# Fourier units on the TensorE, each done as two halves in two successive attention steps

**Trace summary.** The page is one execution under the profiler, slowest core; times in us unless marked ns, Lnnn a source line. Parts: engine busy times, 40 slices in busy tenths (PEclk is TensorE's granted clock), DMA queues, the critical chain, the costliest instruction groups (busy, mean ns, idle before and its releaser), DMA issues. The chain is left out here.

```text
span 2323.0 us, 49561 instructions; the slowest of 8 cores (2309.8 to 2323.0 us)
## 1 busy us (share of the span) xinstructions
PE 2256.8 (97%) x19960; PEld 1582.6 (68%) x19960; DVE 1361.2 (59%) x2141; ACT 1521.1 (65%) x1894; POOL 334.3 (14%) x334
## 2 busy tenths in 40 slices
PE   6999989999999999999998999999999999999998
PEld 3444567777777777777774866758585766758584
DVE  5875245555555555555543766758485766758483
ACT  5443589999999999999995534425252534435252
POOL 2000000000000000000000222313131222313131
PEclk9999999999999999999999999999999999999999
DMA  8654352333333111432313534334253434334241
GB/s 184 149 144 114 65 49 40 45 47 49 45 49 49 42 40 40 87 65 56 65 42 99 202 101 154 114 122 158 71 183 95 159 109 146 123 123 160 64 167 43
DMA packets 197602, 224.23 MB, mean 97 GB/s; under 512 B 131152, under 2 KB 156368, under 8 KB 195920
## 3 DMA queue, kind: packets, MB, share of 16 engines
q1 hardware_dynamic: 146320, 197.46, 28.7%
q0 software_dynamic: 51056, 23.60, 8.7%
HBM read 199.78 MB, written 48.76 MB: 107 GB/s over the span
## 5 line engine op out<-in xcount | busy, mean ns | idle before, releaser
L777 ACT ACTIVATE Eb<-p 128x1024 bf16<-128x1024 f32 x1024 | 966.2, 1038 | 16.8 <-PE p L684 8.7
L709 PEld LDWEIGHTS p<-VA,Eb 128*128 128x128 bf16 x8192 | 546.7, 98 | 222.4 <-issue 4.1
L709 PE MATMUL p<-VA,Eb 128*128 128x129 bf16 x8192 | 637.2, 221 | 2.1 <-issue 1.8
L1095 PE MATMUL p<-mixT,wup 128*128 128x257 bf16 x5632 | 627.7, 275 | 9.0 <-DMA wup<-wup_s 4.4
L1095 PEld LDWEIGHTS p<-mixT,wup 128*128 128x128 bf16 x5632 | 553.7, 98 | 83.5 <-issue 11.5
L1125 ACT ACTIVATE tgv<-p,wcv 128x512 f32<-128x512 f32 x352 | 273.4, 777 | 252.7 <-PE p L1095 252.7
L1178 DVE SCALAR_TENSOR_TENSOR tgv<-p,wcv,tgv 128x512 f32<-128x512 f32 x352 | 264.0, 750 | 91.3 <-ACT tgv L1125 91.2
L1068 PE MATMUL p<-Wdn,aT 128*128 128x512 bf16 x1408 | 308.5, 379 | 0.0
L1039 POOL TENSOR_TENSOR aT<-tgv 128x512 bf16<-128x512 f32 x176 | 223.8, 1271 | 421.7 <-DVE tgv L1179 421.7
L1179 DVE SCALAR_TENSOR_TENSOR tgv<-p,wcv,tgv 128x512 f32<-128x512 f32 x352 | 264.2, 751 | 12.5
L1068 PEld LDWEIGHTS p<-Wdn,aT 128*128 128x128 bf16 x1408 | 137.8, 98 | 165.9
(11 more groups left out here) (174 smaller groups left out, 1835.0 us busy)
## 6 DMA issues: line engine op xcount, KB each, us to landing
wup<-wup_s SPq DMA_DIRECT2D x176, 512.0 KB, 3.8
xt<-x SPq DMA_DIRECT2D x32, 512.0 KB, 4.2
wup_s<-w_up POOLq DMA_DIRECT2D x16, 704.0 KB, 8.8
xA<-x SPq DMA_DIRECT2D x20, 512.0 KB, 4.3
y<-xA SPq DMA_DIRECT2D x20, 512.0 KB, 2.7
QB<-q_s SPq DMA_DIRECT2D x128, 64.0 KB, 2.3
y_s<-Yb SPq DMA_DIRECT2D x64, 128.0 KB, 1.9
xA<-y_s SPq DMA_DIRECT2D x16, 512.0 KB, 6.7
```

The lines of the kernel that those rows point to most:

```text
L709: ins = e.matmul(bank(n, g)[:, idx % 3 * 129:(idx % 3 + 1) * 129], lhsT=Eb[:, si % NE, c, j * 128:(j + 1) * 128], rhs=VA[:, kt, h, :], sta ...
L777: ins = e.activation(out=Eb[:, si % NE, :, :].rearrange("p c n -> p (c n)"), in_=ps[:, 0:1024], func=AF.Exp, scale=0.125)
L1095: ins = e.matmul(pp[:, 255 + half * 257:512 + half * 257], lhsT=wup[n % NW][:, gv, kc, :], rhs=mixF[:, kc * MP + col:kc * MP + col + 257], ...
```

**Timings so far.**

| | before |
|---|---|
| median of 3 runs | 2325.64 us |
| profiled execution, its own time | 2324.49 us |
| span of its slowest core (core 3) | 2323.0 us |
| spans of all cores | 2309.8 to 2323.0 us |
| mean granted TensorE clock, core 3 | 0.992 |
| TensorE matmuls busy | 2256.8 us (97%) |
| ScalarE busy | 1521.1 us (65%) |
| VectorE busy | 1361.2 us (59%) |
| first and last start of an attention exponential | 262.1 and 1243.9 us |

**Reference program.**

```python
z = rmsnorm(x, g_mix) @ w_in                      # q, k, v, u
s = q @ k.T / 8 - slope * abs(pos_q - pos_k)      # per head and per half c = 0, 1
a = softmax(s0) - lam * softmax(s1)
o_da = rmsnorm(a @ v, g_subln) * (1 - lambda_init)
f = fft2(u, axes=(positions, group channels), norm="ortho").real
o_ft = f @ w_ft                                   # per group
x = x + concat(o_da, o_ft) @ w_out
h = rmsnorm(x, g_ffn) @ w_up                      # then convolution, gate
x = x + (silu(gate) * val) @ w_down
y = rmsnorm(x, g_final)
```

**Change tried.** Each z, y and t unit becomes two pieces, the second one step after the first. A z piece is one of its two matmuls, a y piece one matmul of 256 columns where there was one of 512, a t piece four of the eight matmuls. The wait for the bank stands before the first piece, the signal to VectorE behind the second. The turn stays whole. In blocks 1 to 21 the unit starts move from 5, 9, 13, 16, 22, 26 to 4, 8, 12, 15, 21, 26; the starts of block 0 and of the t units stay.

```diff
-                        u = [(s0,) + transform_unit(6 * n - 2 + i) for i, s0 in enumerate((5, 9, 13, 16, 22, 26)) if 6 * n - 2 + i < 128]
+                        u = [(s0,) + transform_unit(6 * n - 2 + i) for i, s0 in enumerate((4, 8, 12, 15, 21, 26)) if 6 * n - 2 + i < 128]
...
+                PIECES = {"z": 2, "y": 2, "t": 2, "turn": 1}
...
-                    def step_z(n, u):
+                    def step_z(n, u, g):
                         p, half = divmod(u, 2)
-                        for g in range(2):
-                            ins = e.matmul(bank(n, 3)[:, g * 256:(g + 1) * 256], lhsT=mix[:, 4 + 2 * half + g, p * 128:(p + 1) * 128], rhs=G[:, 2 * half + g, :], start=(g == 0), stop=(g == 1))
-                        ins.then_inc(s_z, 1)
-
-                    def step_y(n, b):
-                        if b == 0:
+                        ins = e.matmul(bank(n, 3)[:, g * 256:(g + 1) * 256], lhsT=mix[:, 4 + 2 * half + g, p * 128:(p + 1) * 128], rhs=G[:, 2 * half + g, :], start=(g == 0), stop=(g == 1))
+                        if g == 1:
+                            ins.then_inc(s_z, 1)
+
+                    def step_y(n, b, half):
+                        if b == 0 and half == 0:
                             e.wait_ge(s_mbl, 32)
-                        e.matmul(bank(n, 3), lhsT=MB[:, b // 32, b % 32, :], rhs=Zb[b % 2][:], start=True, stop=True).then_inc(s_y, 1)
-
-                    def step_t(n, m):
+                        ins = e.matmul(bank(n, 3)[:, half * 256:(half + 1) * 256], lhsT=MB[:, b // 32, b % 32, :], rhs=Zb[b % 2][:, half * 256:(half + 1) * 256], start=(half == 0), stop=(half == 1))
+                        if half == 1:
+                            ins.then_inc(s_y, 1)
+
+                    def step_t(n, m, half):
                         q, g = divmod(m, 4)
-                        if g == 0:
+                        if g == 0 and half == 0:
                             e.wait_ge(s_y2[q % 2], 32 * (q // 2 + 1))
-                        for k in range(YC):
+                        for k in range(4 * half, 4 * half + 4):
                             ins = e.matmul(bank(n, 3)[:, k * 64:(k + 1) * 64], lhsT=Y2[:, q % 2, k, g * 128:(g + 1) * 128], rhs=T2[:], start=(k == 0), stop=(k == YC - 1))
-                        ins.then_inc(s_f, 1)
+                        if half == 1:
+                            ins.then_inc(s_f, 1)
...
                         for i, (s0, kind, u) in enumerate(uses[n]):
-                            if s0 == kt:
-                                if i >= 1:
+                            piece = kt - s0
+                            if 0 <= piece < PIECES[kind]:
+                                if piece == 0 and i >= 1:
                                     e.wait_ge(*use_evicted(*uses[n][i - 1][1:]))
-                                elif n >= 1:
+                                elif piece == 0 and n >= 1:
                                     e.wait_ge(s_oev, 3 * n)
                                 if kind == "z":
-                                    step_z(n, u)
+                                    step_z(n, u, piece)
                                 elif kind == "y":
-                                    step_y(n, u)
+                                    step_y(n, u, piece)
                                 elif kind == "t":
-                                    step_t(n, u)
+                                    step_t(n, u, piece)
```

**Predicted.** TensorE sets attention's pace: 28 x 0.89 + 4.0 + 7 x 0.22 = 30.5 us per six-unit block, against 29.4 us for exponentials. Gains of 0 to 3 us are given back by weight loads and boundaries: 2325 us, range 2319 to 2331.

**Effect.** The edit cost 0.58% of the run time.

The changed kernel takes 2338.95 us (median) against 2325.34 us for the kernel before. The ratio is 1.0058, with a 95% interval of 1.0045 to 1.0071; on 2325 us that is 10.5 to 16.5 us more. One of the six executions of each kernel, in which the cores of one die ran at a lower clock, is left out of the ratio; without it the medians are 2336.72 and 2325.04 us, 11.7 us apart.

A forecast was written before the change was run, and what follows sets the result against it.

The forecast's parts named there:

- nearly two steps: In attention, the room that unit starts moved by one step were said to leave for each eviction; no eviction time given.
- Cutting y in two: A y unit's 512-column matmul (0.22 us) made two: should cost nothing measurable beyond 64 weight loads.
- The place of a unit: In attention, said not to matter while the TensorE is busy without a break; no size given.
- spreading: Moving half of each unit one step on: perhaps 0 to 3 us to gain around unit-free stretches at block ends.
- The strongest case against: Each half pays 0.05 us at its boundary, 160 units lose 8 us, time 2334 us; chance of slower 0.09.

**Why the prediction was wrong.**

**The forecast was no change (2325 us, at most 2331); measured was 2339 us.** The step that failed is the sentence that starts moved by one step still leave nearly two steps for each eviction (VectorE's copy of a unit's result out of PSUM). It gave the room and never the need: no eviction of VectorE was priced. The main cause of the slowdown is that the TensorE now waits at fixed steps for VectorE to empty the one PSUM bank that all units share. On core 5, blocks 1 to 29, the pieces of units and the turns (the transposes of the last block's result) start 11.7 us late: 5.5 us at step 12, 3.9 us at step 15 and 2.3 us at the turn of the t blocks. (One turn in block 1 is not counted: it comes 0 to 6.0 us late from core to core, and 0 to 5.4 us in the kernel before.) Blocks 2 to 31 grew by 10.7 us on every core. With two of the four copies of a z eviction left out, and the TensorE's instructions unchanged, blocks 2 to 21 went from 618.8 to 609.7 us. With the units moved to where no piece meets an occupied bank (4, 8, 13, 17, 23, 27, the turn at 21), and every unit still in two halves, blocks 2 to 31 took 909.9 us against 911.0 in the kernel before: the loss was gone.

**Step 15: the halves end one step later, and the eviction needs more than what is left.** VectorE and TensorE of the changed kernel in block 14, core 5; a z unit's second half, its eviction, and the next z unit:

```profile
709.33 1.73 DVE L842 CAST Zb<-p 64x256 bf16<-64x256 f32 x4 [2.71 <-PE p L718]
```

```profile
708.88 0.27 PE L718 MATMUL p<-G,mixT 128*128 128x256 bf16 x1
...
710.31 0.62 PE L710 MATMUL p<-VA,Eb 128*128 128x129 bf16 x8
711.20 0.27 PE L718 MATMUL p<-G,mixT 128*128 128x256 bf16 x1 [0.27 <-DVE Zb L842]
```

The half starts at 708.88 us, four copies fill 709.33 to 711.06 us, and the next unit starts at 711.20 us: 2.32 us from start to start. The schedule offers the 0.11 us of the half itself and two plain steps of 0.89 us: the value matmuls of step 15 start at 710.31 us, and after their usual 0.46 us the unit could have started at 710.77 us. It is 0.43 us late. Ten blocks have z units at steps 12 and 15; the second is late by 0.44 us in eight of them and by 0.21 us in two. In the kernel before, the unit ended at step 13 and the next stood at step 16, one step (0.89 us) more room. Here the z unit that waits does not read what is being evicted; only the bank holds it up. The "nearly two steps" of the forecast were counted rightly, as 1.89 us, and are 0.43 us too few.

**Step 12: one step too early for VectorE's chain.** Here the halves have little part: with both halves in one step and the new starts kept, the y unit at step 12 came 5.0 us late in all, against 5.5 us. VectorE at the beginning of block 15 of the changed kernel, core 5:

```profile
734.41 1.63 DVE L120 TENSOR_SCALAR QB<-QBase,dq 64x512 bf16<-64x512 bf16 x4
735.97 0.68 DVE L821 TENSOR_TENSOR sq<-o_t,ssb 128x512 f32<-128x512 f32 x1
736.82 0.69 DVE L825 TENSOR_TENSOR on_t<-sq,gsub 128x512 bf16<-128x512 f32 x1 [0.17 <-DVE sq L821]
737.55 1.73 DVE L842 CAST Zb<-p 64x256 bf16<-64x256 f32 x4
```

```profile
738.30 0.62 PE L710 MATMUL p<-VA,Eb 128*128 128x129 bf16 x8
739.42 0.27 PE L725 MATMUL p<-Zb,mixT 128*128 128x256 bf16 x1 [0.50 <-DVE Zb L842]
```

The bias of the next block and the norm of the last stand in VectorE's queue before the second z eviction, and VectorE works almost without a break from 734.41 us to the end of that eviction at 739.28 us: the queue sets this time, not the step of the z unit. The y unit at step 12 could have started at 738.76 us and starts at 739.42, 0.66 us late; over the ten blocks in which it is late the delay goes from 0.27 to 0.79 us. In the kernel before, at step 13 of the same block and on the same core, it was in time:

```profile
730.97 1.73 DVE L837 CAST Zb<-p 64x256 bf16<-64x256 f32 x4
```

```profile
733.08 0.38 PE L724 MATMUL p<-Zb,mixT 128*128 128x512 bf16 x1
```

The eviction ended at 732.70 us and the unit started at 733.08, 0.38 us later, where a unit that waits starts 0.14 us after the eviction: it had 0.2 us to spare. With the new starts alone, both halves in one step, blocks 2 to 21 still took 615.0 us against 610.2 before; with the halves at the old starts they took 621.5 us. So the new starts cost 4.8 us by themselves, but they are better for halves than the old ones, where the turn at step 19 met an unfinished z eviction as well. The wait at step 12 is for more than the bank: by the program a y unit reads Zb, and half of the columns it reads are what this eviction writes. A second bank alone would not have let a whole y unit start earlier; no run had one.

**The t blocks: the turn at step 19.** A t eviction is one copy of 2.47 us. With the unit ending at step 16 in place of 15, it ends just after the turn wants the bank. Changed kernel, core 5:

```profile
1049.32 2.47 DVE L852 CAST mixT<-p 128x512 bf16<-128x512 f32 x1 [1.78 <-PE p L734]
```

```profile
1051.26 0.62 PE L710 MATMUL p<-VA,Eb 128*128 128x129 bf16 x8
1052.04 0.38 PE L742 MATMUL p<-ident,on_t 128*128 128x128 bf16 x4 [0.16 <-issue]
```

The eviction ends at 1051.79 us; the turn could have started at 1051.72 us and starts at 1052.04, 0.32 us late. The eight t blocks took 244.4 us in place of 242.3. This loss is the halves' alone: it went with the halves put together and stayed with the z eviction shortened.

**That the bank has to be waited for as a whole** is as the Trainium skill says in "PSUM — Partial Sum Buffer", section "PSUM bank collisions raise a hardware error": accesses of two engines are to be kept apart by bank and group of partitions, not by address. By that rule a half that writes only its own 256 columns gains nothing from the other half being free. Every run here waits for the whole bank, so none shows it.

**What held.** Cutting y in two is free, as forecast: 64 whole matmuls held the TensorE for 13.8 us in all on core 5, the 128 halves hold it for 14.0 us. The place of a unit matters little while the bank is free, and spreading gives little: with room for every eviction, which moved the starts too, blocks 2 to 21 took 609.2 us against 610.2, a gain of 1.0 us inside the forecast 0 to 3 us. The strongest case against, 0.05 us for each of 160 units and 2334 us, named the right side but a mechanism that does not show here: the halves with room cost nothing. (It speaks of 0.05 us for each half but adds it up once for each unit; for all 320 halves it would be 16 us and 2342 us.) The rival that was missing was the eviction, 4 x 422 ns plus some 0.6 us from the matmul's start to the first copy and from the last copy to the next matmul, against the steps between two units.

**What stays open.** The median moved 13.6 us, and 11.7 us if the longest execution of each kernel (2665.75 and 2604.45 us) is left out; blocks 2 to 31 account for 10.7 us, which lies within the interval of 10.5 to 16.5 us. The remaining 1 to 3 us were not traced: blocks 0 and 1 and the stage behind attention vary by several microseconds from core to core in both kernels, and the time is that of the slowest core.

**What to carry to other kernels.**

When units share one buffer, price both sides of each pair of neighbours: the steps from the end of one to the start of the next, and the consumer's time to empty it, with what stands before that in the consumer's queue. Cutting a unit in two makes the buffer busy for longer even when it adds no work, and moving a start by one step (0.89 us) can cost more than a slack that no row of waits shows (0.2 us in the block read here). Look also at whether the next unit needs only the buffer or the evicted data too: a second buffer helps the first case alone. Here a schedule without loss was found by moving units until no wait on the buffer was left; the total busy time of the consumer (VectorE 58% here) says nothing of it.

**What the runs showed of the hardware.**

- The recorded idle time of the TensorE is too small for such waits. At step 12 it says 0.50 us where the start moved by 0.66 us, at step 15 it says 0.27 where it moved by 0.43. On core 5 the waits of 325 to 1240 us add up to 6.9 us (3.7 + 2.2 + 1.0), while the starts in that window come 11.4 us late. A matmul is recorded for 0.22 us or more where the next can start 0.06 us later, and the overlap hides the beginning of each wait. The Trainium skill says in "Perfetto Trace Analysis", section "Tensor Engine Instruction (MATMUL, LD_WEIGHTS)", that the end of a matmul in the profile is estimated. The rows are in keeping with it: a half is recorded for 0.27 us, and the matmul behind it starts 0.11 us after it (739.42 and 739.53 us on core 5). The distance between starts is the measure.
- The time of an eviction went by its copies and their columns, not by the number of elements. Four copies of 64x256 from PSUM took 1.73 us (422 ns each) for the same number of elements that one copy of 128x512 moved in 0.69 us, and the copy of 128x512 into a strided target took 2.47 us.
- ScalarE's idle time shows the TensorE's delays if it is read core by core over the same blocks. In blocks 2 to 31 it rose from 6.5 to 15.2 us on every core, 8.7 of the 10.7 us lost, and with room for the evictions it was 4.4 us. The totals of the two profile pages (16.8 and 21.5 us) belong to different cores and contain blocks 0 and 1: over all cores they go from 7.3 to 16.8 us before and from 16.8 to 27.6 us after.
